# Weight rows 4,608 bytes apart in DRAM instead of 4,096

### What does this kernel compute?

```python
h = rms_norm(x, norm1_g[l])
proj = h @ w_in[l]
...
x = x + o @ w_out[l]
h = rms_norm(x, norm2_g[l])
g, u = jnp.split(h @ w_up[l], 2, axis=-1)
g = causal_dwconv(g, conv_w[l], conv_b[l])
x = x + (jax.nn.gelu(g, approximate=False) * u) @ w_down[l]
```

### Which lines change?

The host pads each row of the tiles of w_in, w_out, w_up and w_down (the 4,096 bytes of one partition) to 4,608 bytes with zeros, and the load reads only the first 4,096 of them. w_ckv and the other inputs stay as they are. The slots, the order of the loads, their waits and all computation stay as they are.

```diff
+ROW_PITCH = 2 * BLK + P
...
+        def rows_of(w, n):
+
+            return w[n][:, 0:2 * BLK].rearrange("p (k n) -> p k n", k=2)
+
...
-                src = w_in[(b - 1) * PAIRS + j] if b else w_ckv[j]
+                src = rows_of(w_in, (b - 1) * PAIRS + j) if b else w_ckv[j]
             elif i < UP_AT:
-                src = w_out[i - OUT_AT]
+                src = rows_of(w_out, i - OUT_AT)
             elif i < DOWN_AT:
-                src = w_up[i - UP_AT]
+                src = rows_of(w_up, i - UP_AT)
             else:
-                src = w_down[i - DOWN_AT]
+                src = rows_of(w_down, i - DOWN_AT)
...
+    def spaced(w):
+
+        rows = np.zeros((*w.shape[:2], ROW_PITCH), np.float32)
+        rows[:, :, 0:2 * BLK] = w.reshape(*w.shape[:2], 2 * BLK)
+        return rows
...
-        "w_in": np.concatenate([tiles(block_cols(b)) for b in range(1, len(W_IN_BLOCKS))]),
-        "w_out": w_out, "w_up": w_up, "w_down": w_down,
+        "w_in": spaced(np.concatenate([tiles(block_cols(b)) for b in range(1, len(W_IN_BLOCKS))])),
+        "w_out": spaced(w_out), "w_up": spaced(w_up), "w_down": spaced(w_down),
```

### Where does the old version spend its time?

How to read it: one execution, slowest core, us unless ns; L and a number is a source line. 1 busy time by engine, 2 the same in 40 slices (tenths; PEclk the granted TensorE clock), 3 DMA queues, 4 the chain that set the end, 5 groups by cost and what they waited for, 6 DMA issues and landing times.

```text
span 685.9 us, 7058 instructions; the slowest of 8 cores (678.4 to 685.9 us)
## 1 busy us (share of the span) xinstructions
PE 636.1 (93%) x2660; PEld 319.5 (47%) x2660; DVE 232.7 (34%) x418; ACT 221.4 (32%) x381; POOL 58.2 (8%) x73
## 2 busy tenths in 40 slices
PE   5999999999997999999999999999999998676776
PEld 4778878886854666663333333333333332111111
DVE  3665347876478768770111001110111010000000
ACT  5866235237376778851111101110111010000000
POOL 2010000300364431000000000000000000000000
PEclk9999999999999999999999999999999999999999
DMA  7999522266996899999999999999999999999994
GB/s 229 300 311 340 199 93 92 77 223 215 321 315 189 258 294 333 317 346 331 323 345 332 325 344 321 337 340 320 336 337 329 333 330 327 337 335 321 347 312 161
DMA packets 60667, 198.49 MB, mean 289 GB/s; under 512 B 6950, under 2 KB 13878, under 8 KB 60568
## 3 DMA queue, kind: packets, MB, share of 16 engines
q1 hardware_dynamic: 60042, 196.47, 86.7%
q0 software_dynamic: 592, 1.58, 1.3%
HBM read 197.46 MB, written 0.57 MB: 289 GB/s over the span
## 4 chain that ended last, share of the span: by engine, by line
PE 70%; DMA 19%; DVE 5%; SPq 2%; ACT 2%; issue 1%; ACTq 0%; DVEq 0%
PE bank L1216 22%; DMA w_raw<-in_w_down 17%; PE bank L1152 13%; PE bank L1137 9%; PE bank L1138 9%; PE bank L1139 9%; DVE w_lo L942 3%; DMA x_raw<-in_xT 2%; SPq L586 2%; PE bank L1378 1%; ACT w_hi L731 1%; PE bank L1352 1%; PE bank L1239 1%; PE bank L1334 1%; DVE soft L1039 1%
## 5 line engine op out<-in xcount | busy, mean ns | idle before, releaser
L1216 PE MATMUL bank<-w_raw,x2T 128*66 128x512 f32 x352 | 155.4, 594 | 0.0
L942 DVE TENSOR_TENSOR w_lo<-w_raw,w_hi 128x1024 fp32r<-128x1024 f32 (+1 forms) x104 | 123.9, 1204 | 58.1 <-ACT w_hi L731 57.9
L731 ACT ACTIVATE w_hi<-w_raw 128x1024 fp32r<-128x1024 f32 (+1 forms) x104 | 106.2, 1031 | 52.7 <-PE bank L1139 49.2
L1152 PE MATMUL bank<-w_raw,gated 128*64 128x512 f32 x352 | 92.4, 621 | 31.0 <-DMA w_raw<-in_w_down 29.3
L1137 PE MATMUL bank<-w_hi,acts_hi 128*128 128x512 f32 (+2 forms) x304 | 119.6, 393 | 1.1 <-DVE w_lo L942 1.1
L1138 PE MATMUL bank<-w_lo,acts_hi 128*128 128x512 f32 (+2 forms) x304 | 115.8, 381 | 0.0
L1139 PE MATMUL bank<-w_hi,acts_lo 128*128 128x512 f32 (+2 forms) x304 | 115.4, 380 | 0.0
L1216 PEld LDWEIGHTS bank<-w_raw,x2T 128*66 128x66 f32 x352 | 47.3, 138 | 97.4 <-issue 97.2
L1152 PE MATMUL bank<-w_raw,x2T 128*64 128x512 f32 x352 | 80.4, 598 | 0.0
L1108 DVE SCALAR_TENSOR_TENSOR conv<-bank,conv_par,conv 128x64 f32<-128x64 f32 x88 | 18.9, 278 | 159.1 <-ACT conv L891 158.7
L1152 PEld LDWEIGHTS bank<-w_raw,gated 128*64 128x64 f32 x352 | 20.1, 137 | 102.0 <-DMA w_raw<-in_w_down 80.0
(11 more groups left out here) (172 smaller groups left out, 434.4 us busy)
## 6 DMA issues: line engine op xcount, KB each, us to landing
w_raw<-in_w_up SPq DMA_DIRECT2D x176, 512.0 KB, 18.8
w_raw<-in_w_down SPq DMA_DIRECT2D x87, 512.0 KB, 19.3
w_raw<-in_w_in SPq DMA_DIRECT2D x64, 512.0 KB, 11.8
w_raw<-in_w_out SPq DMA_DIRECT2D x32, 512.0 KB, 8.1
x_raw<-in_xT SPq DMA_DIRECT2D x7, 512.0 KB, 11.4
w_raw<-in_w_ckv SPq DMA_DIRECT2D x8, 328.0 KB, 11.6
resid<-in_xq POOLq DMA_DIRECT2D x1, 528.0 KB, 9.7
x_raw<-in_xT SPq DMA_DIRECT2D x2, 256.0 KB, 5.7
```

The costliest lines, as they stand in the source:

```text
L731: ins = nc.scalar.activation(dst, src, ACT.Copy, scale=scale)
L942: v.tensor_tensor(w_lo[slot][:, :, 0:m], w_raw[slot][:, :, 0:m], wide(w_hi[:, i % HI_RING, :, 0:m]), ALU.subtract).then_inc(lo_ready, 1)
L1152: ins = nc.tensor.matmul(bank[b][OWN * k:OWN * (k + 1), :], lhs(k), w_raw[slot_of[i]][:, k, :], start=first, stop=last)
L1216: ins = nc.tensor.matmul(bank[b][0:ROWS, :], x2T[:, 2 * j + part, :], w_raw[slot_of[i]][:, part, :], start=j == 0 and part == 0, stop=j == ...
```

### What were the times without the change?

| | before |
|---|---|
| time, median of 3 runs | 684.61 us (683.63 to 684.83) |
| profiled execution, its time | 687.76 us |
| its span on the slowest core (core 0) | 685.9 us |
| spans of the 8 cores | 678.4 to 685.9 us |
| busy share PE / DVE / ACT | 93% / 34% / 32% |
| bytes moved by core 0 | 198.49 MB in 60,667 packets |
| mean DMA rate over the span | 289 GB/s |

### What did the forecast say?

The prediction took weight loading to bound the end: about 145 MB from 240 us, 435 us at 333 GB/s. With bytes, packets and rate unchanged it forecast 684 us, range 672 to 692 us.

### What happened to the run time?

The edit cost 0.65% of the run time.

| | before | after |
|---|---|---|
| time, median of 4 runs | 684.72 us (683.63 to 684.95) | 689.02 us (688.15 to 689.64) |
| ratio to before | | 1.0065 (95%: 1.0048 to 1.0083) |
| profiled execution, its time | 687.76 us | 688.54 us |
| spans of the 8 cores | 678.4 to 685.9 us | 682.1 to 686.7 us |
| mean span of the 8 cores | 681.4 us | 684.3 us |

The change is slower by 0.65%, 4.3 us. The execution profiled before lay 3 us above its median, the one after close to its median, so the slowest cores of the two traces differ by 0.8 us only. Some executions, whatever the kernel, show a lower clock on one die and a time some per cent longer; the ratios leave these out. TensorE's clock is not a cause: the mean granted clock of the 8 cores was 0.997 (of the upper level, 2.4 GHz) in both traces.

A forecast was written before the change was run, and what follows sets the result against it.

The forecast's parts named there:

- what bounds the end: From 557 us to the end the chain waits for w_down loads; TensorE's waits for them are 29.3 us, its work untouched.
- No change of rate as likeliest: Weight loads keep 331 to 334 GB/s with spaced rows, so 684 us; chance of within 0.2 per cent 0.34.
- the forecast's own price: About 145 MB load from 240 us to the end; one per cent of rate is worth 4.3 us of the span.
- every long stretch holds 331 to 334 GB/s: Weight reading before the change: this rate whatever tensor is read, so no row shows the even 4,096-byte step slowing reads.
- So the sum is a rate alone.: Weight loads: same bytes and packets, only their places differ, so only the rate counts; 435 us at 333 GB/s from 240 us.
- The way named for a slower end: Weight reads: gaps lose unbroken reading, rate falls 1.5 per cent to 328 GB/s, adding 6.5 us: 691 us; chance slower 0.30.
- The other side: Weight reads: the even step makes 16 streams collide; spacing gives 340 GB/s, saves 9 us: 676 us; chance faster 0.36.

### Why was the prediction wrong?

**The main cause.** The kernel became 0.65% slower (689.02 us against 684.72 us) because the 16 DMA engines of a core, which each load their own share of every tile, drift apart when the rows are 4,608 bytes apart. The spread, which is the time from the first to the last share of a tile to land, was 12.0 us near the end, 6.0 us before (means of the 8 cores, as are the next figures). TensorE consumes from a stock until about 555 us and is on time until then (matmul 2,300 at 554.6 us against 554.5 us). After that each tile counts from its last share: matmul 2,400 starts 5.0 us later, and in the last 30 us of the loads an engine is idle for 5.5 us in place of 3.1 us, since the slow ones finish alone; the loads end 2.9 us later. These traces thus account for 2.9 us of the mean core, where the medians of the slowest core are 4.3 us apart; run again on another chip, the change cost the mean core 4.0 us over six executions. That unequal engines are enough was shown with the rows 4,096 bytes apart: a copy of 37 packets given to one engine alone cost 0.56%, while one of 48 packets over all engines cost 0.17%.

**Right: what bounds the end.** It was said that loads carry the end from 557 us on and that TensorE's work is not touched. Both held: after the change the chain that ended last is again a row of w_down loads, TensorE's waits for them are 31.0 us (29.3 us before) in the slowest cores' traces, and the mean granted clock of the 8 cores is 0.997 in both.

**Right: the mean rate stays.** "No change of rate as likeliest" held: 332.4 GB/s from 300 to 640 us against 332.9 before; a packet took 197.2 ns against 196.8 ns, and no longer than before in w_up and w_down. By the forecast's own price, 4.3 us for one per cent, that difference of rate is worth some 0.6 us (an estimate), and the engines' longer idle time is in it. That every long stretch holds 331 to 334 GB/s was read too widely: from 240 to 300 us it is 321 GB/s in the slowest core of both kernels.

**Wrong: "So the sum is a rate alone."** This is the step that failed. It treated the 16 engines as one pipe, so that equal rate meant equal time, 684 us; measured were 689.02 us. The term left out is the wait for the slowest of 16 streams: from 257 us on an engine is idle 3.5 us longer than before, 2.5 us of it in the last 30 us of the loads. The other engines did not make up for a late one: more than 300 us after the copy on one engine the spread was still 11.1 us. The DMA share says nothing of it, for it is 0.99 to 1.00 from 300 to 660 us in the slowest core of both kernels. None of the profile lines read for the forecast shows the spread; the landing marks do.

**The slower side.** The way named for a slower end was a rate 1.5% lower, 691 us. It came near the time by luck, with a mechanism that did not occur. The other side, streams that collide at an even step so that spacing would help, is contradicted too: no run with rows further apart was faster, and the spread is 5.2 to 6.0 us where all rows follow one another (without the copy on one engine), 8.2 to 12.1 us with rows 4,608 bytes apart, and 10.6 us at 8,192 bytes.

**What makes them drift.** It is the step between rows: with unbroken rows and the tiles as far apart as in the change the time was 0.9985 of the kernel before and the spread 5.5 us. Drift adds up and stays: with w_down's rows 4,096 bytes apart again, spread 11.5 us and 0.37% lost; with w_down's rows alone spaced, 8.2 us and 0.38%. Moving the place at which the shares begin from tile to tile brought 8.9 us and 0.15%, so fixed places are likely a part of it. The rest is open: an even larger step that is a power of two (8,192 bytes) drifted as well, and no run could leave an engine's own rows unbroken with gaps between the engines. Open too is why the whole change, run again, loses 0.69% and the variant with w_down's rows put back 0.37% when their spreads, 12.1 and 11.5 us, are so close; in the mean of the 8 cores over all executions the two are nearer, 4.0 and 3.0 us above the kernel before.

The page "DMA: Bandwidth & Descriptors" of the Trainium skill (section "Latency and other measured facts") reports copies that slow down as the row step grows from 512 KiB (207 GB/s) to 4 MiB (103 GB/s), and names a padding of a few KiB or contiguous tiles as cures. At 4,096 bytes this case shows no such loss to cure: 333 GB/s without padding and 332 GB/s with 512 bytes of it, and contiguous tiles were the faster.

### What carries over to other kernels?

Where loads set the end, look at the spread of the 16 landing marks of a load beside the rate: equal GB/s with a larger spread ended later here, because a tile counts from its last share. Rows that follow one another without gaps kept the engines closest together here, and one small copy that falls on one engine (0.15 MB) cost nearly as much (0.56%) as the change of the whole layout (0.65%). A stock of loaded tiles hid the drift until it was used up, so the cost appeared far from where the drift arose: the spread was larger from 300 us on (6.6 us against 4.3 us), the first late matmuls came after 555 us.

### What was not expected of the hardware?

- Half of the 4,096-byte packets take 159 ns or less in both traces of the comparison, the slowest hundredth over 700 ns, and the mean is 197 ns. At 159 ns for every packet 16 engines would move 412 GB/s (an estimate: 16 x 4,096 bytes in 159 ns); a DMA share of 1.00 at 333 GB/s thus holds a good deal of time in the long packets.
- The spread stopped growing at about 12 us in the changed kernel (12.3 us from 520 to 560 us, 12.0 us from 600 to 640 us).
- With rows 8,192 bytes apart two neighbouring cores got 266 and 295 GB/s in the first 60 us (275 to 283 on all 8 cores with even rows), and the kernel lost 1.22% though a packet took 200.9 ns in the mean, against 200.1 ns with even rows.
